# Streamed rows moved off whole KB in on-chip memory, weights left on whole KB

## The edit

`Memory.put` gets an argument `past`: the tensor then begins that many bytes past a whole KB. The streamed rows of x, of the feed-forward, of the state space branch and of the attention heads get 192, those of the delta branch 224, the merged ones 160; qkv and z get 192 too. All weight buffers stay on whole KB, and the places of the tensors that share memory in the mixer are worked out anew. No instruction is added, removed or put in another order.

```diff
--- before.py
+++ after.py
@@ -173,15 +173,16 @@
 class Memory:
 
 
+
     def __init__(self, nc):
         self.nc, self.at = nc, 2048
 
-    def put(self, name, shape, dt=F32):
+    def put(self, name, shape, dt=F32, past=0):
         n = 4
         for s in shape[1:]:
             n *= s
         unit = 1024 if n >= 1024 else 64
-        self.at = -(-self.at // unit) * unit
+        self.at = -(-(self.at - past) // unit) * unit + past
         t = self.nc.alloc_sbuf_tensor_at(name, shape, dt, offset=self.at)
         self.at += -(-n // 32) * 32
         assert self.at <= 228160, (name, self.at)
@@ -268,7 +269,7 @@
 
     m = Memory(k.nc)
     k.h, k.tmp = m.put("h", [P, ND, S]), m.put("tmp", [P, ND, S])
-    k.xh, k.xl = m.put("x_hi", [P, ND, S], F32R), m.put("x_lo", [P, ND, S], F32R)
+    k.xh, k.xl = m.put("x_hi", [P, ND, S], F32R, 192), m.put("x_lo", [P, ND, S], F32R, 192)
     k.scale, k.ones = m.put("rs", [P, 2, S]), m.put("ones", [P, P])
     k.eps, k.con0, k.one_row = m.put("eps", [P, 2]), m.put("con0", [P, NCON0]), m.put("one_row", [XH_, S])
     k.pv, k.pv2 = m.put("pv", [P, L, NPAR1]), m.put("pv2", [P, L, NPAR2])
@@ -281,7 +282,7 @@
     base = m.at
 
 
-    k.hid_h, k.hid_l = m.put("hid_hi", [P, NF, S], F32R), m.put("hid_lo", [P, NF, S], F32R)
+    k.hid_h, k.hid_l = m.put("hid_hi", [P, NF, S], F32R, 192), m.put("hid_lo", [P, NF, S], F32R, 192)
     late = m.at
 
 
@@ -289,26 +290,27 @@
     k.nega = m.put("nega", [P, 2])
     k.cols, k.pad = m.put("cols", [P, 6 * SH + 8 * DH]), m.put("pad", [P, 2, 3 + S])
     k.hs, k.hd = m.put("heads_ssm", [SH, 5, S]), m.put("heads_dn", [DH, 6, S])
-    k.yd_h, k.yd_l = m.put("yd_hi", [P, DH, S], F32R), m.put("yd_lo", [P, DH, S], F32R)
+    k.yd_h, k.yd_l = m.put("yd_hi", [P, DH, S], F32R, 224), m.put("yd_lo", [P, DH, S], F32R, 224)
     at = m.at
-    k.qkv = m.put("qkv", [P, 3 * DH, S])
+    k.qkv = m.put("qkv", [P, 3 * DH, S], F32, 192)
     k.xbc = k.qkv
     m.at = at
-    k.ys_h = m.put("ys_hi", [P, SI // P, S], F32R)
-    m.at = at + 3 * DH * S * 4
-    work = m.at
+    k.ys_h = m.put("ys_hi", [P, SI // P, S], F32R, 192)
+    work = m.at + 8 * S * 4
+    m.at = work
     k.zd = m.put("zd", [P, DH, S])
     k.dn = {n: m.put("dn_" + n, [P, 1024]) for n in ("eg", "dec", "qd", "kbg", "kdec", "vb", "kk", "aqk", "km")}
     m.at = work
-    k.z = m.put("z", [P, SI // P, S])
+    k.z = m.put("z", [P, SI // P, S], F32, 192)
+    last = m.at
     m.at = work
-    k.ys_l = m.put("ys_lo", [P, SI // P, S], F32R)
+    k.ys_l = m.put("ys_lo", [P, SI // P, S], F32R, 192)
     k.sm = {n: m.put("ssm_" + n, [P, c]) for n, c in (("w", 2048), ("cs", 1024), ("cb", 512), ("bt", 2 * P),
                                                       ("xd", 1024), ("xe", 512))}
     k.sm["state"] = k.act
-    m.at = work + SI // P * S * 4
+    m.at = last
     k.gates = m.put("gates", [P, 2 * ND, S])
-    k.mg_h, k.mg_l = m.put("merged_hi", [P, ND, S], F32R), m.put("merged_lo", [P, ND, S], F32R)
+    k.mg_h, k.mg_l = m.put("merged_hi", [P, ND, S], F32R, 160), m.put("merged_lo", [P, ND, S], F32R, 160)
 
 
     m.at = late
@@ -329,7 +331,7 @@
     m.at = after
     k.pads, k.y = m.put("pads2", [P, 4, 2 + S]), m.put("sums", [P, ND, S])
     m.at = max(m.at, after + 21 * S * 4)
-    k.oin_h, k.oin_l = m.put("heads_hi", [P, ND, S], F32R), m.put("heads_lo", [P, ND, S], F32R)
+    k.oin_h, k.oin_l = m.put("heads_hi", [P, ND, S], F32R, 192), m.put("heads_lo", [P, ND, S], F32R, 192)
     k.att_out = k.tmp
```

## What the kernel has to compute

```python
def swiglu(x, w_in, w_out):
    gate, up = jnp.split(x @ w_in, 2, axis=-1)
    return (jax.nn.silu(gate) * up) @ w_out

# first_block, each of 2 layers; D_MODEL = 1024, D_FF = 2816
h = h + 0.5 * swiglu(rms_norm(h, ffn1_norm[l]), ffn1_w_in[l], ffn1_w_out[l])
u = rms_norm(h, mix_norm[l])
(z_s, xbc, dt_s, qkv, z_d, b_d, a_d, gate_s, gate_d) = jnp.split(u @ w_in[l], split_points, axis=-1)
y_s = mamba2_branch(z_s, xbc, dt_s, ...)
y_d = deltanet_branch(qkv, z_d, b_d, a_d, ...)
merged = (jax.nn.sigmoid(gate_s) * (y_s @ ssm_w_branch[l])
          + jax.nn.sigmoid(gate_d) * (y_d @ dn_w_branch[l]))
h = h + merged @ w_out[l]
h = h + 0.5 * swiglu(rms_norm(h, ffn2_norm[l]), ffn2_w_in[l], ffn2_w_out[l])

# second_block, each of 2 layers
h = rms_norm_2(x, ln_mix_pre[l])
x = x + rms_norm_2(hybrid_mixer(h, rel_bias, w_in[l], ...), ln_mix_post[l])
h = rms_norm_2(x, ln_ffn_pre[l])
x = x + rms_norm_2(conv_ffn(h, w_up[l], conv_w[l], conv_b[l], w_down[l]), ln_ffn_post[l])
```

## Baseline

| | |
|---|---|
| time, median of 3 runs | 2904.34 us (2894.88 to 2907.03) |
| the profiled execution: time, span | 2900.02 us, 2898.7 us |
| mean granted TensorE clock | 0.921 |
| TensorE matmul busy (PE) | 2630.1 us, 91% of the span |
| TensorE weight load busy (PEld) | 2520.6 us, 87% |
| VectorE, ScalarE, GpSimd busy | 1685.3, 1300.2, 371.8 us |
| the chain that ended last | PE 83%, DVE 9%, ACT 5% |

### Profiler output for the unedited kernel

One profiled execution on the slowest core, in us unless ns is written; L12 is line 12 of the kernel. 1 busy time (PEld: TensorE's weight loads), 2 busy tenths in 40 slices (PEclk: granted clock), 3 DMA queues, 4 the chain that ended last, 5 costly groups with the idle time before them and its releaser, 6 DMA issues.

```text
span 2898.7 us, 48142 instructions
## 1 busy us (share of the span) xinstructions
PE 2630.1 (91%) x20220; PEld 2520.6 (87%) x20220; DVE 1685.3 (58%) x2562; ACT 1300.2 (45%) x1880; POOL 371.8 (13%) x190
## 2 busy tenths in 40 slices
PE   8999788987999999998889978999896799878998
PEld 8999778975999999997779858999894799866898
DVE  6646544566566566555455674566554576554774
ACT  5446433532454454464225424454432565434663
POOL 0013212410000000032223210000000141000330
PEclk9999889986999999998889879999996899987999
DMA  6664201620556556554005404565450365521553
GB/s 209 184 181 146 84 1 30 182 80 15 182 180 185 182 182 183 180 152 120 1 1 158 133 1 146 180 200 176 150 155 15 110 192 182 146 79 59 153 182 117
DMA packets 391476, 376.37 MB, mean 130 GB/s; under 512 B 24918, under 2 KB 390364, under 8 KB 391260
## 3 DMA queue, kind: packets, MB, share of 16 engines
q1 hardware_dynamic: 390128, 371.71, 42.2%
q10 hardware_dynamic: 1132, 1.58, 0.2%
HBM read 372.14 MB, written 1.06 MB: 129 GB/s over the span
## 4 chain that ended last, share of the span: by engine, by line
PE 83%; DVE 9%; ACT 5%; issue 1%; POOL 0%; DMA 0%; DVEq 0%; ACTq 0%; SPq 0%
PE psum L657 22%; PE psum L658 22%; PE psum L659 22%; PE psum L1121 4%; PE psum L1112 3%; DVE w_lo L520 1%; ACT w_hi L511 1%; PE psum L1584 1%; PE psum L1126 1%; DVE psum L896 1%; PE psum L2195 1%; PE psum L2169 1%; ACT scores L2208 1%; PE psum L2174 1%; PE psum L1188 0%
## 5 line engine op out<-in xcount | busy, mean ns | idle before, releaser
L657 PE MATMUL psum<-x_hi,w_hi 128*128 128x256 f32 (+1 forms) x3936 | 1131.6, 288 | 63.1 <-DVE x_lo L725 27.3
L658 PE MATMUL psum<-x_lo,w_hi 128*128 128x256 f32 (+1 forms) x3936 | 1125.0, 286 | 0.0
L659 PE MATMUL psum<-x_hi,w_lo 128*128 128x256 f32 (+1 forms) x3936 | 1124.4, 286 | 0.0
L520 DVE TENSOR_TENSOR w_lo<-raw,w_hi 128x1024 fp32r<-128x1024 f32 (+1 forms) x602 | 718.3, 1200 | 668.9 <-ACT w_hi L511 667.9
L511 ACT CAST w_hi<-raw 128x1024 fp32r<-128x1024 f32 (+1 forms) x720 | 723.4, 1023 | 416.9 <-PE psum L659 395.4
L657 PEld LDWEIGHTS psum<-x_hi,w_hi 128*128 128x128 f32 (+1 forms) x3936 | 765.7, 195 | 71.9 <-issue 31.3
L658 PEld LDWEIGHTS psum<-x_lo,w_hi 128*128 128x128 f32 (+1 forms) x3936 | 766.1, 195 | 1.0
L659 PEld LDWEIGHTS psum<-x_hi,w_lo 128*128 128x128 f32 (+1 forms) x3936 | 765.4, 194 | 0.5
L520 POOL TENSOR_TENSOR w_lo<-raw,w_hi 128x1024 fp32r<-128x1024 f32 x118 | 289.1, 2450 | 2026.2 <-ACT w_hi L511 2026.2
L657 PE MATMUL psum<-hid_hi,w_hi 128*128 128x256 f32 x1056 | 299.0, 283 | 0.5 <-DVE hid_lo L2369 0.5
L658 PE MATMUL psum<-hid_lo,w_hi 128*128 128x256 f32 x1056 | 298.8, 283 | 0.0
(11 more groups left out here) (324 smaller groups left out, 3426.5 us busy)
## 6 DMA issues: line engine op xcount, KB each, us to landing
raw<-in_w_in SPq DMA_DIRECT2D x448, 256.0 KB, 3.0
raw<-in_ffn_w_in SPq DMA_DIRECT2D x352, 256.0 KB, 3.3
raw<-in_ffn_w_out SPq DMA_DIRECT2D x176, 256.0 KB, 3.2
raw<-in_w_up SPq DMA_DIRECT2D x176, 256.0 KB, 3.2
raw<-in_w_down SPq DMA_DIRECT2D x88, 256.0 KB, 3.1
raw<-in_ssm_w_branch SPq DMA_DIRECT2D x64, 256.0 KB, 3.1
raw<-in_dn_w_branch SPq DMA_DIRECT2D x32, 256.0 KB, 2.9
raw<-in_w_out SPq DMA_DIRECT2D x32, 256.0 KB, 3.1
```

What stands on the lines that cost most here:

```text
L520: eng.tensor_tensor(k.lo[b % RING][:, 0:n], k.raw[b % RING][:, 0:n], k.hi[b % RING][:, 0:n].bitcast(F32), ALU.subtract).then_inc(k.lo_made ...
L657: nc.tensor.matmul(out, wh, xh, start=start, stop=False, skip_group_check=True)
L658: nc.tensor.matmul(out, wh, xl, start=False, stop=False, skip_group_check=True)
L659: return nc.tensor.matmul(out, wl, xh, start=False, stop=stop, skip_group_check=True)
```

## Forecast, written ahead of the run

The prediction took TensorE to bound the kernel where the change acts. A gain of 51 us on the two large groups plus a few us from smaller ones gave about 2850 us, range 2785 to 2912 us.

## Measured

New time over old: 0.9749, so faster.

| | before | after |
|---|---|---|
| time, median | 2905.69 us (2894.88 to 2910.60, 4 runs) | 2830.14 us (2828.06 to 2837.34, 4 runs) |
| ratio, 95% interval | | 0.9749 [0.9716, 0.9782] |
| profiled execution: time, span | 2900.02, 2898.7 us | 2837.34, 2836.0 us |

The kernel became 75.6 us faster by the medians.

A forecast was written before the change was run, and what follows sets the result against it.

The forecast's parts named there:

- TensorE bounds the kernel and its feeders have slack: Feed-forward stages: TensorE busy for all 100 us of two stretches, VectorE, ScalarE and the DMA well below their limits.
- The change can touch only the overhead of each product, 13.2 ns above 256 columns at one per cycle of 2.4 GHz: TensorE products: one each 119.9 ns against 106.7 ns for 256 columns; the change can touch only the 13.2 ns overhead.
- 3.4 ns of it come from the load beside the stream, 51 us in all: Two large product groups: loading 128 weight columns beside the stream costs 3.4 ns per product; removing it gains 51 us.
- About 10 ns stay even with hardly a load: Products with only 6 weight columns: about 10 ns overhead each remain; winning part of it gives the range's low end.
- A few us from the smaller groups: Smaller groups of products: the offset adds a few us of gain to the 51 us of the two large groups.
- The way to a slower kernel, rows inside a KB cost one more access: Streamed rows starting inside a KB: one more access each, 3.4 ns more per product, 2955 us; chance of slower 0.16.

## Afterwards

### Why the prediction was right, and where its size was luck

The cause of the gain is that TensorE streams a row and loads the next weight slice at the same time, and that the products start more slowly when the two reads begin at the same address within 512 bytes. Moved 192 bytes apart (some rows 160 or 224), the products that made up two thirds of the chain that ended last (66%) start every 113.3 to 118.3 ns where they started every 120.0 ns, and this saved 61.0 of the 62.7 us between the two profiled executions. It is shown from both sides: with the weights moved by the same 192 bytes as the rows the pace of all rows at 192 went back to 120.0 ns and the time to 2896.41 us (0.9965 of before), and with the weights alone moved, and every row on its whole KB, the kernel took 2823.42 us (0.9705 of before; the change itself 0.9749). That it is the load of TensorE and not the writing of the weight blocks by ScalarE and VectorE is read from the trace of before: in 1,201 of these steps no instruction of VectorE, ScalarE or GpSimd was running, and 1,187 of them took exactly 120 ns all the same. The raw blocks that the DMA writes lie on whole KB in every one of these kernels, at 120.0 ns and at 113.3 ns alike. Where on the way from memory the two reads meet is not shown.

- **TensorE bounds the kernel and its feeders have slack.** Right. In 100 us of a feed-forward stage it is busy for 100 us before and after, with 835 and 851 products, and its total wait for low weight parts rose only from 13.4 to 16.1 us.
- **The change can touch only the overhead of each product, 13.2 ns above 256 columns at one per cycle of 2.4 GHz.** Right; the instructions are the same, and the gain is all in the distance of starts.
- **3.4 ns of it come from the load beside the stream, 51 us in all.** Right in its mechanism, wrong in its size. The prediction took the 3.4 ns from products with only 6 weight columns, which started every 116.5 ns, as if these were free of the collision. They were not: their narrow slices began 0 to 168 bytes from the rows, and with the rows moved they start every 113.5 ns. So the collision cost up to 6.7 ns per product, from 120.0 to 113.3, and the change won back 3.8 ns on x, 3.0 on the feed-forward rows and the full 6.7 on the state space rows. That x and the feed-forward rows together gave 52.6 us, close to the 51, is luck: 3.4 ns was the difference of two paces that were both slowed, and the change happened to win back only about half of the full 6.7 on them, because much of their stream ran at 117.8 ns.
- **About 10 ns stay even with hardly a load.** Too much; 6.6 ns are left at the best pace seen, 113.3 ns.
- **A few us from the smaller groups.** They gave 8.4 us, most of it (5.1 us) in the state space branch. The sum forecast 54 us below before; the medians gave 75.6 us, 20 us below the forecast time and inside its range. Of the 75.6 us the traces explain 61.0; they are of two executions that lie only 62.7 us apart.
- **The way to a slower kernel, rows inside a KB cost one more access.** Not seen: rows at 32, 64, 128, 160, 192, 224 and 384 bytes all ran faster on average than on a whole KB, unless the weights lay at the same place.

The Trainium skill, "SBUF — State Buffer", section "Who interferes with whom", gives TensorE two independent read ports, one for the moving operand and one for the weight load, and has only the port pair that VectorE and GpSimd share contend. By that rule the change would have left the time near 2905 us. This case's traces differ, 120.0 against 117.8 and 113.3 ns with nothing but addresses changed, and the measurement decides.

The Trainium skill, "TensorE: Matmul & The Clock Gate", section "Wait — 56ns, not 53.3ns?", gives N columns at 2.4 GHz plus about 2.5 ns from start to start, for bf16; an estimate by it would be 109.2 ns for 256 columns. The best pace of the float32r products here, 113.3 ns, lies 4 ns above it, so these products reach that figure in no run here.

### What to carry to other kernels

When TensorE is busy throughout and its steps are a fixed time longer than the columns need, look at the addresses: the streamed row and the weight slice loaded beside it should not begin at the same place within 512 bytes (120.0 ns here at distances of 0 and 512 bytes, 113.3 to 118.7 ns at the others with 128 weight columns). It is enough to move one of the two, and moving the few weight buffers is the smaller edit (2823.42 us here with eight buffers moved). Take the cost of such a collision from a product that is free of it, not from one that merely loads less.

### What the runs showed of the hardware that was not expected

At one and the same pair of places the pace has two levels. In the kernel after, rows of x at 192 bytes ran at 117.8 ns in one stretch and at 113.3 ns in another, as these windows show (427 and 443 products in 50 us, at the same granted clock):

```profile
45.00:95.00 50.00, 50.00 (x427) 50.00 (x426) 32.65 (x36) 23.10 (x27) 0.00 (x0) 1.00 0.63 190
1919.00:1969.00 50.00, 50.00 (x443) 50.00 (x443) 32.44 (x36) 25.10 (x36) 0.00 (x0) 1.00 0.60 183
```

The level held for up to 188 us. Both in the kernel after and in the one with the weights alone moved it was seen to change where the stream is interrupted, and in three places without any pause, at the products with 6 weight columns: at 2081.5 us of after the steps go from 117.8 to 113.3 ns within two such products, and none is longer than 119 ns. The timeline of after shows an interruption; the steps are 117.8 ns on average in the 15 us before it and 113.3 ns behind it:

```profile
1871.18 0.28 PE L661 MATMUL psum<-x_hi,w_lo 128*128 128x256 f32 x1
1871.39 0.81 PE L1859 MATMUL psum<-con_t,rel_bias 32*6 32x384 f32 x2
1872.12 0.38 PE L659 MATMUL psum<-x_hi,w_hi 128*128 128x256 f32 x1
```

A pause in one and the same stage led to different levels in two kernels: the first feed-forward part of the second layer of the first block ran at 117.8 ns in the kernel after and at 113.3 ns with the weights alone moved. Perhaps the two reads lock to each other in one of two ways; that is not shown, and what picks the level was not tried. The level decides how much of the 6.7 ns is won: x took 116.18 ns on average, which is 64% of its steps at 117.8 and 36% at 113.3 if there were only these two. On a whole KB there was one level, 120.0 ns, in the kernel before, whatever came ahead of it; in the kernel after, 24 steps of the small latent rows, which stayed on a whole KB like their weights, took 118.5 ns on average.
